# A gated linear unit through tanh, and the attention's head steps ahead of the weight split on VectorE

## The diff under test

ScalarE scales the lower sums by 0.5 as it copies them, and takes the tanh instead of the sigmoid of the gate; VectorE's addition becomes a multiply by 0.5 and an addition (`join`), and the product becomes (tanh + 1) times the halved value: sigmoid(z) = (tanh(z/2) + 1) / 2. On VectorE the tick of a tile's first half moves ahead of `lo(t + AHEAD)`.

```diff
@@ ScalarE @@
-                nc.scalar.activation(pool[:, GLU + n % 4, :], lower_sums(t), ACT.Copy).then_inc(W["lower_copied"], 1)
+                nc.scalar.activation(pool[:, GLU + n % 4, :], lower_sums(t), ACT.Copy, scale=0.5)\
+                    .then_inc(W["lower_copied"], 1)
                 if n % 2 == 0:
                     act.wait_ge(emptied["D"], t.emptied("D"))
-                    nc.scalar.activation(pool[:, GLU + n % 4, :], pool[:, GLU + n % 4, :], ACT.Sigmoid)\
+                    nc.scalar.activation(pool[:, GLU + n % 4, :], pool[:, GLU + n % 4, :], ACT.Tanh)\
                         .then_inc(W["glu_done"], 1)
@@ VectorE @@
             for n in range(2 * HC):
                 t = Tile(BASE["glu"] + n)
+                attend(LOCAL_UNITS, 4, SC1, Q, local_ticks(n, 0, 20))
                 lo(t + AHEAD)
-                attend(LOCAL_UNITS, 4, SC1, Q, local_ticks(n, 0, 20))
                 dve.wait_ge(W["lower_copied"], 3 * HC + n + 1)
                 glu = pool[:, GLU + n % 4, :]
-                nc.vector.tensor_tensor(glu, psT[:, t.k % 2, 0:S], glu, ALU.add).then_inc(emptied["D"], 1)
+                join(psT[:, t.k % 2, 0:S], glu, 0.5)
                 if n % 2:
                     dve.wait_ge(emptied["D"], t.emptied("D"))
                     dve.wait_ge(W["glu_done"], n // 2 + 1)
-                    nc.vector.tensor_tensor(hp[:, n // 2, PAD:PAD + S], pool[:, GLU + n % 4 - 1, :],
-                                            pool[:, GLU + n % 4, :], ALU.mult).then_inc(W["conv_in"], 1)
+                    nc.vector.scalar_tensor_tensor(hp[:, n // 2, PAD:PAD + S], pool[:, GLU + n % 4 - 1, :], 1.0,
+                                                   pool[:, GLU + n % 4, :], ALU.add, ALU.mult).then_inc(W["conv_in"], 1)
                 attend(LOCAL_UNITS, 4, SC1, Q, local_ticks(n, 1, 20))
```

## The computation

```
u_conv = (xn @ w_in)[:, 0:2048]                 # 256 x 2048
a, gt = split(u_conv, 2, axis=-1)               # 256 x 1024 each
h = a * sigmoid(gt)
h = causal_dwconv(h, conv_w, conv_b)            # 31 taps
# beside it: q, k, v of 16 heads (64 wide), each head with
p = softmax(q @ k.T * 64 ** -0.5 + bias + mask) # causal by chunks of 64 tokens
o = p @ v
```

## The kernel as it stood

| what | before |
|---|---|
| measured, median of three | 2839.69 us |
| span of the profiled execution | 2835.8 us |
| TensorE busy (multiplies) | 2782.8 us, 98% |
| VectorE busy | 2201.0 us, 78% |
| ScalarE busy | 1517.2 us, 54% |
| stretch 313 to 329 us, TensorE / VectorE / ScalarE busy | 16.00 / 7.76 / 8.94 us of 16 |
| stretch 344 to 360 us | 13.89 / 8.52 / 11.22 us of 16 |
| stretch 376 to 392 us | 14.62 / 8.54 / 11.40 us of 16 |
| stretch 407 to 423 us | 13.94 / 9.90 / 9.96 us of 16 |
| next stage, 438 to 498 us | 60.00 / 55.24 / 27.72 us of 60 |
| granted TensorE clock in all of these | 1.00 of full speed |

### Profiler output for the unedited kernel

One profiled execution on the slowest core, in us unless ns is written; L12 is line 12 of the kernel. 1 busy time (PEld: TensorE's weight loads), 2 busy tenths in 40 slices (PEclk: granted clock), 3 DMA queues, 4 the chain that ended last, 5 costly groups with the idle time before them and its releaser, 6 DMA issues.

```text
span 2835.8 us, 44089 instructions
## 1 busy us (share of the span) xinstructions
PE 2782.8 (98%) x17138; PEld 2477.9 (87%) x17138; DVE 2201.0 (78%) x2756; ACT 1517.2 (54%) x1743; POOL 158.6 (6%) x227
## 2 busy tenths in 40 slices
PE   8999999999999999999999999999999999999998
PEld 8888888888888989999999989999898888788886
DVE  5675458999887799999999976665766777798887
ACT  5544564445556544444444454555645555566666
POOL 4000010010101000000000020111110000000000
PEclk9999999999999999999999999999999999999999
DMA  8575545555555588888888738544415677789985
GB/s 300 220 304 179 182 148 183 191 183 180 186 208 193 213 343 323 328 328 328 327 315 312 285 133 303 175 159 159 149 64 197 263 290 283 268 313 360 338 339 227
DMA packets 116251, 693.22 MB, mean 244 GB/s; under 512 B 14304, under 2 KB 27856, under 8 KB 35344
## 3 DMA queue, kind: packets, MB, share of 16 engines
q1 hardware_dynamic: 110384, 675.33, 63.6%
q10 hardware_dynamic: 4688, 11.01, 1.2%
q0 software_dynamic: 1040, 4.98, 0.5%
HBM read 680.79 MB, written 10.49 MB: 244 GB/s over the span
## 4 chain that ended last, share of the span: by engine, by line
PE 85%; DVE 6%; ACT 4%; issue 3%; DMA 2%; SPq 0%; POOL 0%; DVEq 0%; ACTq 0%; POOLq 0%
PE psT L1437 12%; PE psT L1424 10%; PE psT L1411 6%; PE psT L1412 6%; PE psT L1413 6%; PE psT L1442 6%; PE psT L1425 5%; DVE w_lo L2303 3%; PE psT L1554 3%; ACT w_hi L682 2%; PE psT L2069 2%; PE psT L2071 2%; PE psT L2070 2%; DMA raw<-tiles_dram 2%; PE psT L1556 1%
## 5 line engine op out<-in xcount | busy, mean ns | idle before, releaser
L2303 DVE TENSOR_TENSOR w_lo<-raw,w_hi 128x2048 fp32r<-128x2048 f32 x530 | 1213.5, 2296 | 330.0 <-ACT w_hi L682 326.7
L682 ACT ACTIVATE w_hi<-raw 128x2048 fp32r<-128x2048 f32 x530 | 1009.3, 1910 | 362.4 <-PE psT L1413 125.8
L1424 PE MATMUL psT<-a_both,w_hi 128*128 128x512 f32 x1440 | 506.2, 397 | 3.4 <-issue 2.6
L1437 PE MATMUL psT<-a_both,w_hi 128*128 128x512 f32 x1504 | 472.8, 396 | 0.8 <-DVE pool L2639 0.8
L1425 PE MATMUL psT<-a_both,w_lo 128*128 128x256 f32 x1440 | 400.6, 278 | 0.0
L1442 PEld LDWEIGHTS psT<-a_both,w_lo 128*128 128x128 f32 x1504 | 282.6, 188 | 66.7
L1424 PEld LDWEIGHTS psT<-a_both,w_hi 128*128 128x128 f32 x1440 | 270.2, 188 | 66.6 <-issue 4.5
L1442 PE MATMUL psT<-a_both,w_lo 128*128 128x256 f32 x1504 | 295.7, 278 | 0.0
L1425 PEld LDWEIGHTS psT<-a_both,w_lo 128*128 128x128 f32 x1440 | 271.0, 188 | 0.3
L1411 PE MATMUL psT<-a_both,w_hi 128*128 128x256 f32 x784 | 229.5, 293 | 9.6 <-DVE w_lo L2476 4.0
L1437 PEld LDWEIGHTS psT<-a_both,w_hi 128*128 128x128 f32 x1504 | 229.1, 189 | 1.2 <-issue 1.1
(11 more groups left out here) (469 smaller groups left out, 5113.0 us busy)
## 6 DMA issues: line engine op xcount, KB each, us to landing
raw<-tiles_dram SPq DMA_DIRECT2D x531, 1024.0 KB, 5.3
pool<-ada_tiles_dram SPq DMA_DIRECT2D x96, 1024.0 KB, 5.0
bias_rows_dram<-pool ACTq DMA_DIRECT2D x1, 8192.0 KB, 55.8
pool<-bias_rows_dram SPq DMA_DIRECT2D x40, 128.0 KB, 4.5
raw<-tiles_dram SPq DMA_DIRECT2D x12, 256.0 KB, 8.3
pool<-bias_rows_dram SPq DMA_DIRECT2D x40, 64.0 KB, 4.6
pool<-mem_dram SPq DMA_DIRECT2D x4, 512.0 KB, 9.0
pool<-x_dram ACTq DMA_DIRECT2D x1, 2048.0 KB, 11.7
```

The costliest lines, as they stand in the source:

```text
L682: nc.scalar.activation(w_hi[:, t.k % SPL, :], raw[:, t.k % RAW, :], ACT.Copy).then_inc(hi_done, 1)
L1424: nc.tensor.matmul(dst.rearrange("p (h s) -> p h s", h=2), wh, a_both[:, :, a, :], start=first, stop=False)
L1437: nc.tensor.matmul(dst, w_hi[:, t.k % SPL, k * P:k * P + P], a_both[:, :, (k + at) % DC, :], start=k == 0, stop=False)
L2303: nc.vector.tensor_tensor(w_lo[:, t.k % SPL, :], raw[:, t.k % RAW, :], w_hi[:, t.k % SPL, :].bitcast(F32), ALU.subtract).then_inc(lo_done, 1)
```

## Expected

The prediction took TensorE, busy for 98% of the span, to bound the kernel. Removing 5.7 us of stalls, with 0.7 us kept for late bias rows and table loads at zero, gave 2839.7 - 5.7 + 0.7 = 2834.7 us, range 2830.5 to 2839.5.

## Measured

Change in run time: +0.33%.

The changed kernel takes 2852.24 us (median of six runs, 2846.90 to 2855.64) against 2840.64 us for the kernel before (median of six). The ratio is 1.0033, with a 95% interval of 1.0019 to 1.0047: 0.33% slower, where 2834.7 us was predicted with a range that ended at 2839.5 us.

A forecast was written before the change was run, and what follows sets the result against it.

The forecast's parts named there:

- Which stalls there were, and what they waited for: Gated linear stage, about 313 to 440 us: TensorE pauses four times, 5.7 us in all, for VectorE's head copy from PSUM.
- the later low part would hold up no multiply: VectorE's low part handles weights for three tiles later, so putting it off by a head step reaches no multiply.
- the new order would take them away here: Gated linear stage: VectorE's head step ahead of the low part removes TensorE's waits for head copies, 5.7 us at most.
- the whole stall: TensorE's 2.06 us idle until 415.12, behind VectorE's low part at 411.17; copy at least 2.3 us sooner, stall gone.
- The allowance for late rows: Gated linear stage: bias rows requested later could hold a head step back; about 0.7 us of the stalls kept.
- The strongest way to the other side: Bias rows late in all 16 head steps, 0.7 us each, less 5.7 us: 2845 us; slower by over 0.2%, chance 0.09.
- The table loads counted as zero: ScalarE, gated linear stage: 13 loads fall away, one more is put off, 16.7 us; counted zero, no TensorE wait names ScalarE.
- a change in the stage is kept behind it: Behind the gated linear stage TensorE runs without a pause, so the gain made in the stage is kept.

## Afterwards

### Why the prediction was wrong

**The main cause.** With VectorE's head step ahead of the low part of weights, the bias rows that the head step adds to its scores came late. The DMA queue asks for them behind a tile load, that load waits for a low part, and the low part now waits for a head step that waits for rows: a circle, in which each lateness is handed on. VectorE waited 46.2 us for rows in the gated linear stage (0.2 us before), TensorE 13.4 us for the copies of head outputs (5.7 us before), and its clock fell to 1.2 GHz (0.50 granted) at three pauses. The stage took 135.6 us on TensorE instead of 122.5, and the kernel 2852.24 us instead of 2840.64. With the rows asked for ahead of the tile load and all else as in the change, it took 115.8 us, without a pause, and the kernel came to 2836.94 us against 2841.09 for the kernel before (ratio 0.9980). With the order on VectorE changed alone it came to 2862.70 us against 2841.09.

**Which stalls there were, and what they waited for: right.** The prediction gave the stage 5.7 us of pauses, each at a head's copy held up by the low part in front of it. With the head step in front, the rows asked for ahead of the tile load and the sigmoid kept, all of them went, and the stage lost 6.7 us (122.5 to 115.8). It also held that the later low part would hold up no multiply: TensorE waited for none.

**That the new order would take them away here: this step failed.** The prediction had the head's copy come at least 2.3 us sooner with the low part out of its way, and the whole stall go. That lets the head step start once its scores are there; the bias rows, the third thing that it waits for, were named only as an allowance, and their way was not timed. From the first request to the start of the head step it takes 5.8 us (343.54 to 349.31 in the changed kernel), and in the kernel before VectorE had other work and waits in front for all of that time, the 2.29 us of the low part last. So it was at the very stall that the prediction read: the rows landed at 413.33, the low part ended at 413.46, and the head step began at 413.49. In the changed kernel a late head step begins 0.16 us after its rows land, so that this one could not have come sooner at all. Where VectorE gives up the work in front, it gets a wait for rows in its place.

**The allowance for late rows: mis-sized.** It was 0.7 us in the sum, which no row gives. Measured, TensorE's pauses did not shrink by 5.0 us (5.7 - 0.7) but grew by 7.7 us. The strongest way to the other side, at a chance of 0.09, named late rows as the cause and took 0.7 us of lateness in each of 16 head steps, which gave 2845 us. Only ten of the 16 first steps stand ahead of a low part, and nine of them were late: VectorE waited 5.1 us in the mean (46.2 / 9), and these steps started 1.1 to 8.9 us behind the end of their scores, against 4.5 to 6.4 us in the kernel before. The lateness grew over each row of three such steps, by way of the circle, which the prediction did not see.

**The clock: left out.** The prediction priced a pause at its length. The pauses of 3 to 5 us came with stretches at half clock, and 5.4 us of the stage's 13.1 us are products that took longer.

**The table loads counted as zero: this failed too, to the other side.** The prediction argued that no wait of TensorE names ScalarE. But the wait names only the last releaser, VectorE's copy; the copy stood behind a low part, the low part waited for ScalarE's high part (43.3 us of such waits in the stage, 34.0 us without the loads), and the high parts came late by table loads of 1.283 us. With the tanh form alone, which has one load where there were 13, the kernel took 2836.31 us against 2841.09 (ratio 0.9980), and the stage 115.9 us: it removes every stall. In the change as made, it gives back 5.4 us of the stage (140.94 with the order alone, 135.55 with both).

**That a change in the stage is kept behind it: it held.** In the next stage TensorE has no pause that could take the difference up, and the medians moved by 11.6 us where the stage moved by 13.1. Of the 6.6 or 6.7 us that the kernels without stalls gained in the stage, their medians show 4.2 to 4.8 us, within the intervals.

### What to carry to other kernels

Before an instruction is moved ahead of another in an engine's order, list everything that it waits for, transfers too, and ask of each what hid its lateness so far; then follow the moved-back instruction to what it releases, and look for a circle. When the last releaser in the waits is one engine, follow what that engine waited for, two and three steps back: 16.7 us of table loads that no wait of TensorE named were worth 6.6 us of its time. Ask for small transfers that the next step needs ahead of a large one that is needed only some tiles later.

### What the runs showed of the hardware that was not expected

Six times TensorE stood idle for 3.0 to 5.2 us in the stage, three times each in the changed kernel and with the order changed alone, and each time its clock fell to 1.2 GHz before the idle time was over. Shorter idle times did not always leave it alone. The kernel before had them up to 2.1 us and kept the full clock in the stage. With only the rows asked for earlier, TensorE stood idle for 1.94 us, went on at 411.77, and was granted half the clock from 413.06 to 416.47 (0.51 from 413 to 415 us):

```profile
411.00:413.00 2.00, 1.23 (x7) 1.17 (x8) 1.17 (x6) 1.85 (x6) 0.82 (x2) 1.00 0.74 221
413.00:415.00 2.00, 2.00 (x8) 1.67 (x7) 0.23 (x1) 1.99 (x4) 0.82 (x2) 0.51 0.72 303
```

A long row of the same products has two paces at the same granted clock of 1.00. In the gates stage a tile's 32 products took 5.547 us in the profiled execution of the kernel before and 5.65 us in all six other profiled kernels, from the stage's first tile to its last, 5.1 us over the stage. In the gated linear stage both paces occur in every kernel, and outside the stretches at half clock the pace changes only where TensorE has done a head's products or paused. One of the six is the kernel before with a changed request order, which was measured equal to it (0.9987 to 1.0013), so the pace is not taken for a property of the kernel; what sets it stays open.

GpSimd's scaling of a head's two halves takes 0.82 us when VectorE does no low part beside it, and 2.78 to 3.11 us in the changed kernel where one starts right behind it (3.11 us at 340.72, with the low part at 340.86). In the stage this adds up to 32.8 us of GpSimd instead of 13.2, and it cost TensorE nothing, since the kernel with early rows had it too (33.1 us) and no pause. The Trainium skill, "SBUF — State Buffer", section "Who interferes with whom", says that a VectorE instruction with two inputs in SBUF, which the low part is, contends with a GpSimd instruction that reads SBUF; these spans agree, with 3.11 us against 0.82.
